# A hybrid decoder layer on 8 cores: stacked taps for the long convolution of blocks 1 to 3, and all four heads of the sample's states on chip

## The edit

It has two parts.

1. In blocks 1 to 3 the long convolution works on stacked taps. SP copies `cbp` into `stk` in `uniA`: partition 32 a + i of `stk[:, k, q]` holds channel 32 q + i of group k, shifted by a columns (a = 0..3). One product then sums 4 taps of 32 channels: 128 rows, 32 output columns, written to the partitions 32 q .. 32 q + 31 of the bank. A group has 8 steps m of four products q; a unit (k, g) has the steps 2 g and 2 g + 1. GpSimd builds the weights of a group in one instruction (`taps`) from an identity and a small table, `cw_stack`. The units move from beside products c = 0..11 to c = 2..11. Block 0 keeps the diagonals. In block 3 the up-products move behind the second layer norm.
2. All four heads of the states are loaded at once, each in two halves; heads 2 and 3 lie in the places of the final gain, `w_ple`, and two buffers of the feed-forward part. The final gain is loaded again behind the state stage and `w_ple` with the next stage's inputs. VectorE (states 0 to 7) and ScalarE (8 to 15) multiply the states by their decay beside TensorE's products, and four additions of 512 columns follow instead of 16 fused updates.

The diff, cut to its core:

```diff
 def projections(b):
     for k in range(4 if b else 0):
         yield ("glu", b, k)
+        if k % 2:
+            yield ("stk", b, k // 2)
...
-        for u in conv[c * 4 // 3:(c + 1) * 4 // 3]:
+        for u in conv[max(c - 2, 0) * 8 // 5:max(c - 1, 0) * 8 // 5] if c < 12 else ():
             yield u
...
-        if b and c in (6, 9, 12):
-            yield ("lnacc", b, c // 3 - 1)
+        if b and c in (7, 10, 12):
+            yield ("lnacc", b, c // 3 - 1 if c < 12 else 3)
...
-        yield ("up", b - 1, 0, 0)
+        if len(rngs(b)) == 1:
+            yield ("up", b - 1, 0, 0)
         yield ("lvl", b, 0, 1)
         yield ("ln", b, 4, 0)
-        for q in range(1, 4):
-            yield ("up", b - 1, 0, q)
         for r in range(1, len(rngs(b))):
             for piece in range(5):
                 yield ("ln", b, piece, r)
+        for q in range(2 - len(rngs(b)), 4):
+            yield ("up", b - 1, 0, q)
...
+    S0flat = [[uniA[...].bitcast(F32) for j in range(2)] for i in range(2)]
+    S0flat += [[gfin_bc[:], wple_sb[...]], [uniP[:], uniD[:, 0:2048]]]
+    convx = gluf_s[:]
+    stk = uniA[:, 0:16 * 668].rearrange("p (k g n) -> p k g n", k=4, g=4)
...
 # pe_program, cconv
+                if b:
+                    if g == 0:
+                        pe.wait_ge(*done("taps", b, k))
+                        pe.wait_ge(*done("stk%d" % (k // 2), b, 15))
+                    for r, (c0, c1) in enumerate(rngs(b)):
+                        o = bank("cconv", b, k, r)
+                        for m in range(2 * g, 2 * g + 2):
+                            for q in range(4):
+                                ins = pe.matmul(o[32 * q:32 * q + 32, 0:c1 - c0], lhsT=taps(k)[:, q * 8 + m, :], rhs=stk[:, k, q, 4 * m + c0:4 * m + c1], start=m == 0, stop=m == 7)
...
 # act_program, statesv
+                act.wait_ge(*done("S0b_hi", h))
+                act.wait_ge(*drained("eg", b, u[2]))
+                for s8 in range(8):
+                    ins = act.activation(out=S0f[h][1][:, s8, :], in_=S0f[h][1][:, s8, :], func=AF.Identity, scale=egts[:, 8 + s8, h:h + 1])
...
 # dve_program, const
-                dve.memset(cbp[:, :, 0:30], 0.0)
+                dve.memset(cbp[:], 0.0)
...
 # dve_program, statesv and stateso
+                dve.tensor_tensor(out=S0f[h][0], in0=S0f[h][0], in1=egts[:, 0:8, h].unsqueeze(2).to_broadcast([128, 8, 128]), op=ALU.mult)
...
-                    for s4 in range(4):
-                        s = g4 * 4 + s4
-                        ins = dve.scalar_tensor_tensor(out=S0f[h % 2][:, s, :], in0=S0f[h % 2][:, s, :], scalar=egts[:, s, h:h + 1], in1=bank("s", b, t, h, g4)[:, tcols(s4)], op0=ALU.mult, op1=ALU.add)
+                    four = S0flat[h][g4 // 2][:, g4 % 2 * 512:g4 % 2 * 512 + 512]
+                    dve.tensor_tensor(out=four, in0=four, in1=bank("s", b, t, h, g4), op=ALU.add)
...
 # pool_program: pin, tail of block 1, cconv, eg
+                if b == 0:
+                    pool.dma_start(out=wple_sb[:], in_=w_ple...)
+                pool.dma_start(out=cwS, in_=cw_stack)
+                pool.tensor_tensor(out=fold, in0=ident_b[:, 0:64], in1=ident_b[:, 64:128], op=ALU.add)
+                pool.tensor_tensor(out=I4, in0=fold[:, 0:32], in1=fold[:, 32:64], op=ALU.add)
+                for kk in ((0, 1) if k == 0 else (k + 1,) if k < 3 else ()) if b and g == 0 else ():
...
+                    pool.tensor_tensor(out=taps(kk), in0=I4.unsqueeze(1).to_broadcast([128, 32, 32]), in1=cwS[:, kk * 32:(kk + 1) * 32].unsqueeze(2).to_broadcast([128, 32, 32]), op=ALU.mult)
-                for gg in ((0, 1) if g == 0 else (g + 1,) if g < 3 else ()):
+                for gg in () if b else ((0, 1) if g == 0 else (g + 1,) if g < 3 else ()):
...
-                pool.dma_start(out=wple_sb[:], in_=w_ple...)
...
 # sp_program
+            elif kind == "stk":
+                h = u[2]
+                for k in (2 * h, 2 * h + 1):
+                    for r in range(len(rngs(b))):
+                        sp.wait_ge(*drained("gluv", b, k, r))
...
+                for a in range(4):
+                    for q in range(4):
+                        sp.dma_start(out=stk[32 * a:32 * a + 32, 2 * h:2 * h + 2, q, 0:n], in_=cbp[32 * q:32 * q + 32, 2 * h:2 * h + 2, a:a + n])
...
-                sp.dma_start(out=o_S_s[h], in_=S0f[h % 2]...)
-                if h < 2:
-                    sp.wait_ge(*done("S_out%d" % h, h))
-                    sp.dma_start(out=S0f[h]..., in_=st_S[h + 2])
+                for j in range(2):
+                    sp.dma_start(out=o_S_s[h][:, j * 1024:j * 1024 + 1024], in_=S0flat[h][j])
+            elif kind == "gain":
+                sp.wait_ge(*done("S_out2", 1))
+                sp.dma_start(out=gfin_bc[:], in_=g_fin.to_broadcast([128, D]))
```

More of the change, by code:

```diff
@@ L273, in schedule @@
                 yield ("xin", 0, t)
+            yield ("gain",)
         order = norm_order_last(nt) if b == LASTB else norm_order(nt)
@@ L1696, in pool_program @@
             elif kind == "pin":
+                if b == 0:
+                    pool.dma_start(out=wple_sb[:], in_=w_ple.rearrange("p (k c) -> p k c", c=D)).then_inc(*landed("wple", 0))
                 for t in range(nt):
@@ L1742, in pool_program @@
                     at_group("wi", b, 5)
+            elif kind == "tail" and b == 1:
+                pool.wait_ge(*done("dgc", 0, 3, 3))
+                pool.dma_start(out=cwS, in_=cw_stack).then_inc(*landed("cwS_in", 0))
+                pool.tensor_tensor(out=fold, in0=ident_b[:, 0:64], in1=ident_b[:, 64:128], op=ALU.add).then_inc(*sig("c_fold", 0))
+                pool.wait_ge(*done("c_fold", 0))
+                pool.tensor_tensor(out=I4, in0=fold[:, 0:32], in1=fold[:, 32:64], op=ALU.add).then_inc(*sig("c_fold", 1))
+                pool.wait_ge(*done("c_fold", 1))
             elif kind == "coef" and u[2] == 9:
@@ L1779, in pool_program @@
             elif kind == "eg":
-                pool.dma_start(out=wple_sb[:], in_=w_ple.rearrange("p (k c) -> p k c", c=D)).then_inc(*landed("wple", 0))
                 for tt in range(4):
@@ L1873, in sp_program @@
                 sp.dma_start(out=dtb_bc[:], in_=dt_b.to_broadcast([128, 4])).then_inc(*landed("dtb", 0))
+            elif kind == "stk":
[3 more added lines that the diff above has]
+                        sp.wait_ge(*drained("gluv", b, k, r))
+                if h == 0:
+                    sp.wait_ge(*drained("wout", b - 1, sum(BLOCKS[b - 1]) - 1, 1))
+                    sp.wait_ge(*done("cbp_head", b))
+                    if b == 1:
+                        sp.wait_ge(*done("S_out0", 1))
+                        sp.wait_ge(*done("S_out1", 1))
+                        sp.wait_ge(*filled("s", 0, BLOCKS[0][0], 3, 3))
+                n = NT + 28
+                for a in range(4):
+                    for q in range(4):
+                        sp.dma_start(out=stk[32 * a:32 * a + 32, 2 * h:2 * h + 2, q, 0:n], in_=cbp[32 * q:32 * q + 32, 2 * h:2 * h + 2, a:a + n]).then_inc(*landed("stk%d" % h, b, a * 4 + q))
             elif kind == "gfin":
                 sp.wait_ge(*filled("qkv", 0, 5, last_range(0)))
-                sp.dma_start(out=gfin_bc[:], in_=g_fin.to_broadcast([128, D])).then_inc(*landed("gfin", 0))
-                for h in range(2):
-                    sp.dma_start(out=uniA[:, h * 4096:(h + 1) * 4096].bitcast(F32), in_=st_S[h]).then_inc(*landed("S0f_in%d" % h, h))
+                for h in range(4):
+                    for j in range(2):
+                        sp.dma_start(out=S0flat[h][j], in_=st_S[h][:, j * 1024:j * 1024 + 1024]).then_inc(*landed("S0f_in%d_%d" % (h, j), 0))
             elif kind == "xa":
```

74 lines of the change are left out of this document (53 added, 21 removed).

## The computation

```python
u = RMSNorm(x) @ w_in                 # c_val 512 | c_gate 512 | q k v 3*512 | z 512 | beta 4 | a 4
glu = c_val * sigmoid(c_gate)
conf = swish(LayerNorm(causal_dwconv(glu, conf_dw_w) + conf_dw_b))      # 31 taps, 512 channels
q, k, v = silu(causal_dwconv(qkv, dn_conv_w))                           # 4 taps
o, S = gated_delta_chunked(l2norm(q), l2norm(k), v, g, beta, S0)        # 4 heads of 128 x 128 states
x = x + concat(conf, RMSNorm(o) * silu(z)) @ w_out
x = x + (silu(gate) * val) @ w_down   # [gate|val] = causal_dwconv(RMSNorm(x) @ w_up), 3 taps
x = x + (p @ w_ple) * sigmoid(x @ w_ple_gate)
y = RMSNorm(x)
```

## Baseline

| | us |
|---|---|
| median of the runs (three) | 1617.43 |
| lowest and highest | 1614.9, 1636.3 |
| the profiled execution | 1614.72 |
| its span on the slowest core (core 5) | 1613.6 |
| TensorE busy in that span | 1378.7 |
| VectorE, ScalarE, GpSimd busy | 752.0, 597.2, 615.1 |

### Its profile

How to read it: one execution, slowest core, us unless ns; L and a number is a source line. 1 busy time by engine, 2 the same in 40 slices (tenths; PEclk the granted TensorE clock), 3 DMA queues, 4 the chain that set the end, 5 groups by cost and what they waited for, 6 DMA issues and landing times.

```text
span 1613.6 us, 30597 instructions; the slowest of 8 cores (1599.9 to 1613.6 us)
## 1 busy us (share of the span) xinstructions
PE 1378.7 (85%) x9280; PEld 768.6 (48%) x9280; DVE 752.0 (47%) x1303; ACT 597.2 (37%) x1105; POOL 615.1 (38%) x1095
## 2 busy tenths in 40 slices
PE   4776745898989988897999969997899899799996
PEld 2445534444656543344555434554555544455442
DVE  3354555524656545324555445323566626433215
ACT  3543331255444223345444223335544404233204
POOL 4416442375645212663444102651544312433100
PEclk9998767999999999998999989999899999899998
DMA  7731026622544687424444767312334368544361
GB/s 140 144 78 34 4 89 196 105 53 49 98 81 84 136 172 150 83 40 73 79 78 81 145 146 164 70 27 53 65 74 80 73 124 205 103 90 83 72 124 66
DMA packets 31162, 153.67 MB, mean 95 GB/s; under 512 B 3872, under 2 KB 8992, under 8 KB 17184
## 3 DMA queue, kind: packets, MB, share of 16 engines
q0 software_dynamic: 18720, 113.94, 40.0%
q1 hardware_dynamic: 12288, 37.77, 6.7%
HBM read 250.81 MB, written 15.55 MB: 165 GB/s over the span
## 4 chain that ended last, share of the span: by engine, by line
PE 70%; DVE 8%; issue 7%; ACT 7%; DMA 5%; POOL 2%; DVEq 0%; ACTq 0%; SPq 0%; POOLq 0%
PE pb L956 19%; PE pb L989 9%; PE pb L645 7%; PE pb L725 7%; PE pb L970 6%; PE pb L657 2%; PE pb L1015 2%; PE pb L943 2%; DMA wr<-w_in 2%; DVE hb L1298 2%; PE pb L827 2%; PE pb L630 1%; PE pb L846 1%; PE pb L634 1%; PE pb L619 1%
## 5 line engine op out<-in xcount | busy, mean ns | idle before, releaser
L956 PE MATMUL pb<-hTf,wr 128*128 128x512 bf16 x1408 | 342.0, 389 | 7.4 <-ACT szT L1087 5.7
L956 PEld LDWEIGHTS pb<-hTf,wr 128*128 128x128 bf16 x1408 | 134.3, 100 | 147.7 <-issue 21.9
L989 PE MATMUL pb<-wr,uniA 128*128 128x512 bf16 x704 | 156.9, 382 | 9.0 <-issue 5.9
L1836 POOL TENSOR_TENSOR dgf<-ident_b,consts_sb 128x384 bf16<-128x384 bf16 x176 | 142.3, 831 | 0.0
L725 PE MATMUL pb<-cbp,dgc 128*128 128x512 bf16 (+2 forms) x620 | 128.8, 348 | 8.7 <-POOL dgc L1756 8.7
L1756 POOL TENSOR_TENSOR dgc<-ident_b,consts_sb 128x1024 bf16<-128x1024 bf16 x64 | 119.8, 1880 | 39.3 <-PE pb L725 21.5
L645 PE MATMUL pb<-hTa,wr 128*128 128x512 bf16 x512 | 127.3, 394 | 2.3 <-DVE qkT L1457 2.3
L989 PEld LDWEIGHTS pb<-wr,uniA 128*128 128x128 bf16 x704 | 68.4, 98 | 90.5 <-issue 12.0
L1244 ACT ACTIVATE sig<-pb,consts_sb 128x512 f32<-128x512 f32 x110 | 68.4, 623 | 104.8 <-PE pb L970 83.2
L1193 ACT ACTIVATE PTm<-pb 128x512 bf16<-128x512 f32 x102 | 60.9, 597 | 104.0 <-PE pb L827 103.5
L619 PE MATMUL pb<-ident_b,hb 128*128 128x128 bf16 x408 | 36.8, 245 | 67.6 <-DVE hb L1298 58.3
(11 more groups left out here) (343 smaller groups left out, 2530.3 us busy)
## 6 DMA issues: line engine op xcount, KB each, us to landing
wr<-w_up POOLq DMA_DIRECT2D x44, 1024.0 KB, 8.6
wr<-w_in POOLq DMA_DIRECT2D x24, 1024.0 KB, 10.7
wr<-w_down POOLq DMA_DIRECT2D x16, 1024.0 KB, 8.5
wr<-w_out POOLq DMA_DIRECT2D x8, 1024.0 KB, 9.4
wr<-w_pg POOLq DMA_DIRECT2D x8, 1024.0 KB, 10.3
y_p<-uniC SPq DMA_DIRECT2D x16, 512.0 KB, 2.8
uniC<-x_p SPq DMA_DIRECT2D x13, 512.0 KB, 6.3
uniA<-x_p SPq DMA_DIRECT2D x13, 512.0 KB, 15.0
```

The costliest lines, as they stand in the source:

```text
L956: ins = pe.matmul(o[:, 0:c1 - c0], lhsT=wbuf(("wu", b, i))[:, kc, q * 128:(q + 1) * 128], rhs=htf(c0, c1)[:, kc, :], start=kc == 0, stop=k ...
L989: ins = pe.matmul(bank("down", b, h, t), lhsT=act_rows(t * 128, t * 128 + 128)[:, k0 + kk, :], rhs=wbuf(("wd", b, h, g))[:, kk, :], start= ...
L1836: ins = pool.tensor_tensor(out=dgf[ui][:, q, :, :], in0=ident_b[:].unsqueeze(1).to_broadcast([128, 3, 128]), in1=fw3[:, :, chunks[q]].unsq ...
```

## On the chip

Run time went down by 2.8%.

Before: 1617.4 us in the median shown with the prediction, 1614.9 the fastest. After: 1575.0 us (1572.5 to 1575.8), ratio 0.972 with a 95% interval of 0.967 to 0.977. The forecast was 1554 (1530 to 1598): the direction and the range held, but of the 63 us that the sum promised some 42 came.

What follows compares the result with a forecast made beforehand. TensorE was taken as the bound (busy 85% of the span), except at block 0's states. 1614.7 - 48.1 (convolution) - 9 (stall) - 8 (states) - 3 (up-products) + 5 (new waits) = 1551.6, or 1554 us on the median's scale; range 1530 to 1598.

Steps and rivals of the forecast that it cites:

- The long convolution: Blocks 1 to 3: convolution products fall from 87.6 to 39.5 us in all, a gain of 48.1 us.
- the lower end: Convolution units: the four products of a step run beside each other, so a step costs one stream, 0.2166 us.
- the stall: TensorE's wait beside the first diagonals, blocks 1 and 2: 5.62 us falls to 1.85; gain 9 us, bounds 0 and 14.
- So I cost the copies at nothing: Copies into stk: 0.45 us per issue, 3.6 to land, needed at about 315 us in block 1; no cost.
- Rival (c): Copies into stk don't overlap, 3.6 us each: late by 78 us per block, time 1788 us; chance 0.06.
- The states: Block 0's sample states: shorter updates and no late reload; gain 8 us, bounds -3 and 12.
- The up-products: End of block 3's projections: layer norm starts about 3.5 us sooner, covered by up-products; gain 3 us, bounds -3 and 6.
- The new waits: Blocks 1 to 3: 3 us for late tap sets and 2 us for late squares and drains.
- Rival (a): Convolution products run only two tiles at a time: gain 27.4 us, time 1575 us; chance 0.15.
- (b): Convolution products don't overlap: 105.8 us against 87.6, time 1621 us, slower than before; chance 0.08.
- Rival (d): Another engine becomes the bound beside the q, k and v products: 8.5 us per block, time 1579 us; chance 0.11.

Runs made afterwards that it cites:

- x_oneq: Changed kernel with all eight products of each convolution unit writing the same quarter of the output partitions; 1623.3 us.
- x_states: Changed kernel with the convolution's part undone, keeping the new states and block 3's new place of the up-products; 1605.5 to 1609.3 us, ratio 0.996 to the kernel before.
- x_comb2: Changed kernel with w_out's first bank set to bank 4, copies sent group by group, and convolution begun beside product 4; 1548.4 to 1552.7 us.
- x_qouter: Changed kernel with both products of one output quarter in a row before the next quarter, within each convolution unit; 1575.2 us.

## Afterwards

### Why the prediction was right in direction and 20 us too low

**The long convolution: right mechanism, mis-sized term.** The prediction took "the lower end", four products in one stream, and x_oneq shows that it is so. But it added 0.161 us for each of two changes of shape, at each of 16 units. Measured is 0.09 for entering (0.96 - 0.87) and 0.11 for leaving (0.54 = 2 x 0.217 + 0.11), and nothing between two units in a row (0.98 = 4 x 0.217 + 0.11); as six pairs of units follow each other, a block has 10 such changes there and back, not 16. From the first product of each unit to what follows, the blocks' units take 8.6, 8.6 and 10.4 us where they took 28.8, 28.8 and 33.8: 64 us less. The 30 entries take back 3, so the gain is 61, not 48; near 4 of it are the slow products behind the stall, which the prediction counted with the stall. Of the two pages of the Trainium skill that the prediction weighed, that on "TensorE: Matmul & The Clock Gate" ("Part 3: Packing small matmuls") would have made a step 0.27 us, an estimate by its 2.38 times for three tiles; the trace has 0.217. That on "TensorEngine Tiling (Array Packing)" ("Key Properties") has a change of tiling mode drain the engine; the trace has the 0.09 and 0.11 us above, and does not tell what they are made of.

**"So I cost the copies at nothing": the step that failed.** Of its three numbers two were too small. An issue takes 0.6 us and not 0.45, and a copy lands after 11 us in the median (15.12 for the last of the first half), not after 3.6. The 3.6 is the median of 15 loads of 64 KB that took 2.4 to 6.9 us each. The first product was reached at 313.6 on that core, about when I had it; the copies landed at 321.2. Rival (c) named the place and had the price wrong, as the copies do overlap each other. I counted issues and distances and did not read the DMA share of the stretch in which they would run. The trace of before has it: with the weights alone the DMA engines were full until 315 us, and free behind that (columns of the earlier trace rows):

```profile
290.00:315.00 25.00, 18.23 (x105) 9.13 (x104) 14.70 (x15) 6.45 (x11) 9.61 (x14) 0.91 1.02 165
315.00:325.00 10.00, 10.00 (x43) 4.31 (x42) 1.61 (x4) 4.42 (x6) 5.29 (x6) 0.89 0.05 11
```

In the changed kernel 2.2 MB of copies come on top of the 4.2 MB of weights (285 to 325 us). It cost 15 us of waits (7.1, 5.0 and 2.9, median of cores) and about 2 us of half clock behind each of the longer ones, 19 us in all. That is more than the 12 us that the convolution and the stall together gave beyond the forecast (61 + 8 for 48 + 9).

**The w_out bank: not seen.** 4.8 us of wait and 2.1 us of lower clock behind it (16.11 against 13.98 us for 64 products), 7 us; the 2.1 are nearly all of the last stretch's +2.3. No row of the trace of before would have shown it, but the waits of the same kind in blocks 1 and 2 (4.8 and 1.5 us) did show that w_out's first bank depends on the turn, and the change moves units that take and hold banks.

**The states: mis-sized.** Shorter updates, as forecast: four additions in 2.48 us for 4.22. But the second head's decay took 2.66 us where the others take 1.23, and two scalings of the next rows took 3.8 us together (1.41 elsewhere), both while GpSimd made products for kdx, so that the second distance between heads did not shrink (10.9 us; 10.7 before). The third is 10.3 for some 12, and only the first, 7.6, is in the 7 to 8 us that were forecast. From the first head to w_out the median of cores is 42.9 to 43.1 us in every profiled kernel with the new states and 47.4 to 47.8 in the four with the old, so the stage itself gained 4.7 us, not 8. The start of w_out moved by only 1.6 us in the profiled execution of the changed kernel and by 2 to 5 in the others, as the first head starts at 222.8 to 226.5 us; that spread is there already when block 0's q, k and v products end (69.1 to 73.1 us). What of it reaches the end stays open: three pairs of kernels with and without gave -2, 1 and 4 us, so 8 us is excluded and a few are not.

**The stall: right, and larger.** TensorE idles 0.8 to 1.9 us there, for 5.6, and no slow products follow: some 4 us of idle per block and nearly 2 of lower clock (28.8 us of convolution before, where full clock throughout gives 26.9), against 4.5 in all. **The up-products: right.** TensorE stands 5.48 and 3.50 us for ScalarE before it comes to them, but x_states, which has the new order alone in block 3, is 4.8 us shorter in that stage, against 3. **The new waits: right.** Squares and drains cost 1.2 us in blocks 1 and 2 and 2.1 in block 3, against 5 in all, and the taps none in the changed kernel. Rival (a) fell with x_oneq, (b) too. x_oneq is (b)'s case, and its 1623 us lie near (b)'s 1621 by luck: its units take 87 us where (b) had 106, and the waits for the copies (13 to 17 us) and for w_out's banks, which (b) did not have, come on top. Rival (d) went beyond these 1.2 to 2.1 us only where the units were moved back (3.6 in x_comb2).

In us: 61 from the convolution (the slow products behind the stall are in it), 8 from the stall, 2 from the states and 3 to 5 from the up-products, less 15 for copies, some 4 for the clock behind them, 7 for the bank, 4.5 for squares and drains, and 1 to 2 for weights that were not yet there. That leaves 41 to 45 of gain, where the stages show 42. That the total came within the range is in part luck: the 12 us that the convolution and the stall gave beyond the forecast made up for nearly half of the 26 us of copies, clock and bank that the sum did not have.

### What to carry to other kernels

A transfer that is added is costed in the stretch where it will run: read the DMA share there first, and take a landing time from a row under the same load. Products of 32 columns on four quarters run at four times the rate inside a unit, in both orders that were tried; with the changes of shape at its ends a unit of 8 (0.54 + 0.09 us) is 2.7 times as fast as eight products in a row. Where buffers go out in turn, a change far away can decide which one is handed out at a critical place; a wait that appears in a stage that was not touched is looked for there first.

### What the hardware showed that I had not expected

Products that wait for their quarter are passed by later ones: the order within a unit did not matter (0.55 and 0.54 us), and in x_oneq the next unit began some four products early. The Trainium skill has matrix products start and end strictly in order ("TensorE: Matmul & The Clock Gate", "Part 3: Packing small matmuls"); in order, x_qouter's unit would have taken five streams, 1.08 us, so here the measurement decides. And beside the weights 16 copies of 67 KB need only some 2 us longer than 4 of 270 KB with the same bytes, from the first issue to the last landing (21.5 to 25.2 and 19.0 to 22.7 us per core), though their issues are spread over 10 us and not over 2.
